# Expert rows of a top-2-of-8 mixture fetched and stored by indirect DMA, in place of one-hot matmuls

**Trace summary.** How to read it: one execution, slowest core, us unless ns; L and a number is a source line. 1 busy time by engine, 2 the same in 40 slices (tenths; PEclk the granted TensorE clock), 3 DMA queues, 4 the chain that set the end, 5 groups by cost and what they waited for, 6 DMA issues and landing times.

```text
span 1453.5 us, 18163 instructions
## 1 busy us (share of the span) xinstructions
PE 1376.2 (95%) x6295; PEld 1124.8 (77%) x6295; DVE 1218.3 (84%) x1287; ACT 868.1 (60%) x784; POOL 40.1 (3%) x34
## 2 busy tenths in 40 slices
PE   4798899999999999979999999999999999999994
PEld 1687778888878777778888888888888888888883
DVE  6999868888878757759899897998998989989986
ACT  1443364334464345356777777777777777777772
POOL 0026000000000000000000000000000000000000
PEclk8899999999999999969999999999999999999997
DMA  9997748999745845649999999999999999999941
GB/s 315 359 375 245 237 159 289 300 304 310 244 155 186 321 138 196 218 157 354 337 361 356 344 367 326 370 354 337 368 360 337 362 338 360 357 333 369 347 169 45
DMA packets 211825, 427.33 MB, mean 294 GB/s; under 512 B 13968, under 2 KB 53912, under 8 KB 211776
## 3 DMA queue, kind: packets, MB, share of 16 engines
q1 hardware_dynamic: 210960, 424.03, 82.9%
q0 software_dynamic: 816, 2.69, 0.8%
HBM read 425.64 MB, written 1.05 MB: 294 GB/s over the span
## 4 chain that ended last, share of the span: by engine, by line
PE 86%; DVE 8%; ACT 2%; issue 2%; SPq 1%; DMA 1%; DVEq 0%; ACTq 0%
PE bank L1664 11%; PE bank L1666 11%; PE bank L1665 11%; PE bank L1363 6%; PE bank L1365 6%; PE bank L1364 6%; PE bank L1688 6%; PE bank L1687 6%; PE bank L1686 6%; PE bank L1381 3%; PE bank L1383 3%; PE bank L1382 3%; PE bank L1645 2%; DVE acc L861 2%; DVE lo L838 2%
## 5 line engine op out<-in xcount | busy, mean ns | idle before, releaser
L1237 DVE TENSOR_TENSOR lo<-raw,hi 128x2048 fp32r<-128x2048 f32 x261 | 597.0, 2290 | 93.2 <-ACT hi L465 88.4
L465 ACT ACTIVATE hi<-raw 128x2048 fp32r<-128x2048 f32 x261 | 499.9, 1918 | 155.8 <-PE bank L1666 78.8
L1664 PE MATMUL bank<-hi,g_hi 128*128 128x512 f32 x704 | 279.0, 396 | 0.3 <-DVE g_lo L1249 0.3
L1666 PE MATMUL bank<-hi,g_lo 128*128 128x512 f32 x704 | 274.7, 390 | 0.0
L1665 PE MATMUL bank<-lo,g_hi 128*128 128x512 f32 x704 | 274.1, 389 | 0.0
L459 ACT ACTIVATE hi<-raw 128x2048 fp32r<-128x2048 f32 x92 | 175.8, 1917 | 161.0 <-PE bank L1365 92.1
L838 DVE TENSOR_TENSOR lo<-raw,hi 128x2048 fp32r<-128x2048 f32 x92 | 214.0, 2333 | 43.0 <-ACT hi L459 42.8
L1363 PE MATMUL bank<-hi,h_hi 128*128 128x512 f32 x496 | 201.4, 406 | 16.1 <-DVE h_lo L935 10.5
L1364 PE MATMUL bank<-lo,h_hi 128*128 128x512 f32 x496 | 196.0, 395 | 0.0
L1365 PE MATMUL bank<-hi,h_lo 128*128 128x512 f32 x496 | 195.8, 395 | 0.0
L861 DVE SCALAR_TENSOR_TENSOR acc<-raw,sc,acc 128x256 f32<-128x256 f32 x368 | 162.5, 513 | 8.7 <-DMA raw<-in_ada_w 8.7
(11 more groups left out here) (193 smaller groups left out, 1272.1 us busy)
## 6 DMA issues: line engine op xcount, KB each, us to landing
raw<-in_moe_w_gate_up SPq DMA_DIRECT2D x160, 1024.0 KB, 5.7
raw<-in_moe_w_down SPq DMA_DIRECT2D x88, 1024.0 KB, 6.1
raw<-in_ada_w SPq DMA_DIRECT2D x48, 1024.0 KB, 6.5
raw<-in_ret_w_in SPq DMA_DIRECT2D x24, 1024.0 KB, 6.2
raw<-in_ffn_w_gate_up SPq DMA_DIRECT2D x44, 512.0 KB, 4.8
raw<-in_sgu_w_in SPq DMA_DIRECT2D x16, 1024.0 KB, 14.5
raw<-in_moe_w_gate_up SPq DMA_DIRECT2D x32, 512.0 KB, 5.5
raw<-in_ffn_w_down SPq DMA_DIRECT2D x11, 1024.0 KB, 4.9
```

Of the source, the lines that this page charges most:

```text
L465: nc.scalar.activation(hi[w % SPLIT_RING][:], raw[k][:], copy).then_inc(split_hi, 1)
L1237: V.tensor_tensor(lo[w % SPLIT_RING][:], raw[k][:], hi[w % SPLIT_RING][:].bitcast(f32), ALU.subtract).then_inc(units_dve, 1)
L1664: mm(bank[b][:], gh, wh[:, cols], start=kt == 0, stop=False)
L1666: last = mm(bank[b][:], gl, wh[:, cols], start=False, stop=kt == KT - 1)
```

**Old kernel.**

| what | value |
|---|---|
| time, median of 3 | 1456.0 us |
| the profiled execution | 1455.25 us, span 1453.5 us |
| PE busy / DVE busy / ACT busy over the span | 95% / 84% / 60% |
| chain that ended last: PE / DVE / ACT | 86% / 8% / 2% |
| 128x2048 split on DVE (L1237) / on ACT (L465), mean | 2290 / 1918 ns |
| `m_sel` done on DVE; first `pick` starts; first expert matmul starts | 632.2; 635.97; 643.50 us |
| last expert matmul starts | 1429.51 us |
| `x_sb` done, last norm multiply done (DVE) | 1445.18, 1450.47 us |
| 1 MB expert load, median from issue to landing | 5.7 us |

**Reference program.**

```python
def moe_swiglu(h, w_router, b_router, w_gate_up, w_down):
    logits = (t @ w_router) + b_router            # t: (256, 1024), 8 experts
    top_v, top_i = lax.top_k(logits, 2)
    wts = jax.nn.softmax(top_v, axis=-1)
    gates = jnp.sum(jax.nn.one_hot(top_i, 8) * wts[..., None], axis=1)
    for e in range(8):                            # FFN_DIM = 2816
        g, u = jnp.split(t @ w_gate_up[e], 2, axis=-1)
        y = y + gates[:, e:e + 1] * ((jax.nn.silu(g) * u) @ w_down[e])
    return y
...
    x = x + g2 * moe_swiglu(h, ...)
return rmsnorm(x, final_norm_g)
```

**Patch.**

`xn` is written to device memory. A table there, filled by four indirect stores, gives for each expert and slot the token's row, and where its output goes. Except for the first expert, tokens are fetched by an indirect load of 512 KB and transposed by eight matmuls; except for the last, outputs are stored ungated by an indirect store of 512 KB into `y_rows`, which is zeroed at the start. At the end both rows of each token are read back, weighted, gated and added to `x_sb`; the last expert alone is scattered by matmul. The counting of tokens for the branch goes behind the slots, and each engine takes the branch before the last output's work, which stands in both arms.

```diff
+        xn_rows = nc.dram_tensor("xn_rows", (SEQ, D_MODEL), f32).ap()
+        table = nc.dram_tensor("table", (P * 2 * NE, 2), i32).ap()
+        y_rows = [nc.dram_tensor(f"y_rows{i}", (2 * SEQ + P, D_MODEL), f32).ap() for i in range(2)]
...
@@ ScalarE @@
-            def take_output(units):
+            def take_output(units, stored):
+                act.wait_ge(y_stored, stored)
                 act.wait_ge(units_pe, units + W_MOE)
                 for half in range(2):
-                    nc.scalar.activation(y_hi[:, 512 * half:512 * half + 512], bank[4 + half][:], copy).then_inc(y_out, 1)
+                    nc.scalar.activation(y_sb[:, 512 * half:512 * half + 512], bank[4 + half][:], copy).then_inc(y_out, 1)
...
@@ GpSimd @@
+            pool.wait_ge(xn_ready, 8)
+            pool.dma_start(xn_rows.rearrange("(c p) n -> p c n", p=P), xn[:, :, :]).then_inc(xn_stored, 16)
+            def zero_rows(i, zeroed):
+                nc.gpsimd.memset(yacc[:, :, :], 0.0).then_inc(yacc_zero, 1)
+                pool.wait_ge(yacc_zero, zeroed)
+                for part in range(2):
+                    pool.dma_start(y_rows[i][SEQ * part:SEQ * part + SEQ, :].rearrange("(c p) n -> p c n", p=P),
+                                   yacc[:, :, :]).then_inc(y_stored, 16)
+            def gather_rows(col):
+                pool.indirect_dma_start(out=xg[:], out_offset=None, in_=xn_rows,
+                                        in_offset=bass.IndirectOffsetOnAxis(ap=rows_of[:, col, 1:2].bitcast(u32), axis=0)) \
+                    .then_inc(xg_full, 16)
+            def store_rows(i, col):
+                pool.indirect_dma_start(out=y_rows[i],
+                                        out_offset=bass.IndirectOffsetOnAxis(ap=rows_of[:, col, 0:1].bitcast(u32), axis=0),
+                                        in_=y_sb[:], in_offset=None).then_inc(y_stored, 16)
+            def read_back(i, stored):
+                pool.wait_ge(y_stored, stored)
+                for c in range(NCH):
+                    pool.dma_start(rb[:, c, :, :], y_rows[i][0:2 * SEQ, :].rearrange("(r c p) n -> c p r n", r=2, p=P)[c]) \
+                        .then_inc(back_full[c], 16)
+            zero_rows(0, 1)
+            nc.gpsimd.memset(pick_t[0:1, 0, 0:2].bitcast(f32), 0.0).then_inc(y_out, 2)
+            pool.wait_ge(row_ready, 1)
+            for c in range(NCH):
+                for r in range(2):
+                    pool.wait_ge(table_full, 16 * (2 * c + r + 1))
+                    pool.indirect_dma_start(out=table, out_offset=bass.IndirectOffsetOnAxis(ap=row_at[:, c, r:r + 1], axis=0),
+                                            in_=own_row[:, c, r, :], in_offset=None).then_inc(table_full, 16)
+            pool.wait_ge(table_full, 80)
+            pool.dma_start(rows_of[:, :, :], table.rearrange("(p k) j -> p k j", p=P)).then_inc(rows_full, 16)
+            pool.wait_ge(rows_full, 16)
+            pool.wait_ge(xn_stored, 16)
+            pool.wait_ge(y_stored, 32)
+            gather_rows(2)
+            for e in range(NE - 1):
+                if e < NE - 2:
+                    pool.wait_ge(gathered, 2 * (e + 2))
+                    gather_rows(2 * (e + 2))
+                pool.wait_ge(y_out, 2 * (e + 1) + 2)
+                store_rows(0, 2 * e)
+            read_back(0, 32 + 16 * (NE - 1))
+            pool.wait_ge(most_done, 2)
+            n_most = pool.value_load(most_i[0:1, 0:1], min_val=0, max_val=SEQ)
...
@@ VectorE: slots, and the work moved behind them @@
+            link(V.scalar_tensor_tensor(out=slot[:, :, :], in0=bank[ADA_BANK][:, 0:16].rearrange("p (c e) -> p c e", c=NCH),
+                                        scalar=1.0, in1=m_sel[:, :, :], op0=ALU.add, op1=ALU.mult))
+            link(V.tensor_scalar(slot[:, :, :], slot[:, :, :], 1.0, None, ALU.subtract))
+            def output_weights():
+                dve.wait_ge(exp_done, 1)
+                link(V.tensor_scalar(wsel[:, :, 0], wts[:, :, 1], 1.0, None, ALU.add))
+                link(V.reciprocal(wsel[:, :, 0], wsel[:, :, 0]))
+                link(V.tensor_tensor(wsel[:, :, 1], wts[:, :, 1], wsel[:, :, 0], ALU.mult))
+                for r in range(2):
+                    ins = V.tensor_tensor(last_at[:, :, r], oh[:, r, :, NE - 1], wsel[:, :, r], ALU.mult)
+                link(ins)
+                link(V.reduce_sum(gate_last[:], last_at[:, :, :], AX.X))
+            def token_rows():
+                for r in range(2):
+                    ins = V.tensor_tensor(tok_pos[:, :, r, :], oh[:, r, :, :], slot[:, :, :], ALU.mult)
+                link(ins)
+                pos, over, to = (tok_at[:, i, :, :] for i in range(3))
+                link(V.reduce_sum(pos, tok_pos[:, :, :, :], AX.X))
+                link(V.tensor_scalar(over, pos, float(P), 1.0 - 2 * NE * P, ALU.is_ge, ALU.mult))
+                link(V.scalar_tensor_tensor(out=to, in0=topf[:, :, 0:2], scalar=2.0, in1=over, op0=ALU.mult, op1=ALU.add))
+                link(V.scalar_tensor_tensor(out=to, in0=pos, scalar=2.0 * NE, in1=to, op0=ALU.mult, op1=ALU.add))
+                V.tensor_copy(row_at[:, :, :], to).then_inc(row_ready, 1)
+            def most_tokens():
+                dve.wait_ge(most_done, 1)
+                link(V.reduce_max(most[:], bank[2][:, 0:8], AX.X))
+                V.tensor_copy(most_i[:], most[:]).then_inc(most_done, 1)
...
@@ VectorE: per expert @@
-            def scatter_add(n, c, col, b):
-                dve.wait_ge(scattered, n)
-                for half in range(2):
-                    cols = slice(512 * half, 512 * half + 512)
-                    last = V.scalar_tensor_tensor(out=yacc[:, c, cols], in0=bank[b + half][:],
-                                                  scalar=gates[:, c, bass.ds(col, 1)], in1=yacc[:, c, cols],
-                                                  op0=ALU.mult, op1=ALU.add)
-                last.then_inc(yacc_done, 1)
-                dve.wait_ge(yacc_done, n)
-            def output_lo(n):
-                dve.wait_ge(y_out, n * 2)
-                dve.wait_ge(g_ready, n * 2)
-                for half in range(2):
-                    cols = slice(512 * half, 512 * half + 512)
-                    last = V.tensor_tensor(y_lo[:, cols], bank[4 + half][:], y_hi[:, cols].bitcast(f32), ALU.subtract)
-                last.then_inc(y_split, 1)
...
-                    if u in (6, 10):
-                        c = (u - 6) // 4
-                        scatter_add(turn * NCH + (c + 1), c, e, 6)
-                    if u == 13:
-                        dve.wait_ge(pick_tr, one + 1)
-                        pick_tokens(e + 1)
+                    if u == 4 and picks:
+                        pick_tokens(NE - 1)
...
@@ VectorE: end @@
+            def add_rows(c, back, final):
+                dve.wait_ge(back_full[c], back)
+                a, b = rb[:, c, 0, :], rb[:, c, 1, :]
+                link(V.tensor_scalar(a, a, wsel[:, c, 0:1], None, ALU.mult))
+                link(V.scalar_tensor_tensor(out=a, in0=b, scalar=wsel[:, c, 1:2], in1=a, op0=ALU.mult, op1=ALU.add))
+                link(V.tensor_tensor(a, a, gate2[:], ALU.mult))
+                ins = V.tensor_tensor(x_sb[:, c, :], x_sb[:, c, :], a, ALU.add)
+                if final:
+                    ins.then_inc(x_ready, 1)
+                else:
+                    ins.then_inc(rows_added, 1)
+            def last_output(final):
+                for half in range(2):
+                    cols = slice(512 * half, 512 * half + 512)
+                    dve.wait_ge(units_pe, W_MOE + NE * FU)
+                    V.tensor_tensor(y_sb[:, cols], bank[4 + half][:], gate2[:, cols], ALU.mult).then_inc(y_gated, 1)
+                for half in range(2):
+                    cols = slice(512 * half, 512 * half + 512)
+                    dve.wait_ge(y_hi_ready, half + 1)
+                    V.tensor_tensor(y_lo[:, cols], y_sb[:, cols], y_hi[:, cols].bitcast(f32), ALU.subtract) \
+                        .then_inc(y_split, 1)
+                dve.wait_ge(rows_added, NCH)
+                for half in range(2):
+                    cols = slice(512 * half, 512 * half + 512)
+                    for c in range(NCH):
+                        dve.wait_ge(scattered, 2 * half + c + 1)
+                        ins = V.scalar_tensor_tensor(out=x_sb[:, c, cols], in0=bank[(6, 0)[c] + half][:],
+                                                     scalar=gate_last[:, c:c + 1], in1=x_sb[:, c, cols],
+                                                     op0=ALU.mult, op1=ALU.add)
+                        if final and half:
+                            ins.then_inc(x_ready, 1)
...
+                add_rows(c, 16, False)
             n_most = dve.value_load(most_i[0:1, 0:1], min_val=0, max_val=SEQ)
+            counts = seq[0], roots[0]
             with dve.If(n_most > P):
-                V.tensor_scalar(slot[:, :, :], slot[:, :, :], float(P), None, ALU.subtract).then_inc(slots_ready, 1)
```

(216 more changed lines are left out.)

103 lines of the change are left out of this document (66 added, 37 removed).

**Predicted.** The prediction took TensorE's matmuls to bound the expert stage: 1456 less 37.5 for the stage and 2 for its start gives 1416.5; it forecast 1417.5 us, range 1410 to 1436.

**Outcome.** Change in run time: -2.9%.

The kernel after takes 1414.49 us, the median of 4 runs (1413.22 to 1416.47), against 1456.57 us before. The ratio is 0.9713, 95% interval 0.9696 to 0.973. The profiled execution took 1416.47 us, the longest of the four, with a span of 1414.8 us.

The account below looks back on a forecast made before the run.

Parts of the forecast that it names:

- the experts' stage: All eight experts: length is the sum of TensorE's matmuls, so matmuls removed there save 37.5 us together.
- the entry: Start of the expert stage, a serial chain: fewer matmuls and slot operations bring the first pick about 2 us forward.
- the end: After the last matmul: expected unchanged, x complete about 15.5 us behind it, as before.
- scatter matmuls: Two groups of four matmuls in every expert, both 1.8 us, leave TensorE: 14.5 us over eight experts.
- gather matmuls: Each expert's token gather on TensorE, 3.5 us, goes: 28 us over eight, the useless one in the last expert included.
- 6 us of transposes: Cost set against the saved gather: eight transposes in seven experts, reckoned 0.9 us per eight, 6 us in all.
- one-hot transposes: Seven transposes of the one-hot pairs leave TensorE, saving about 1.4 us.
- VectorE isn't the limit: In the expert stage VectorE, busy 82.5 of 93 us, loses some 5 us per expert and doesn't become the limit.
- the hidden branch: At the kernel's end, the branch's 3.82 us on VectorE move ahead of the last output.
- two add-backs: VectorE, after the last splits and before its branch: four 1024-wide operations each, about 9 us together.
- The DMA, the loose step: Expert-stage transfers: 386 GB/s wanted, 387 seen; danger case about 340 GB/s, 105 us per expert, kernel near 1490 us.
- a full ring: Weight buffer of eleven units, about 30 us ahead at the stage's start, covers a deficit down to roughly 370 GB/s.

**Why the prediction was right, and where one step was loose.**

It forecast 1417.5 us and 1414.5 were measured, inside the range of 1410 to 1436. Its sum had 37.5 us for the experts' stage, 2 for the entry and nothing for the end; the traces show 38.7, 2.2 and 0.8, together 41.7 of the 42.1 us by which the medians differ. The 1 us between its sum (1416.5) and its forecast stood for nothing that it named.

**The main cause: matmuls taken off TensorE in the experts' stage.** The prediction summed 14.5 us of scatter matmuls, 28 us of gather matmuls less 6 us of transposes, and 1.4 us of one-hot transposes, and wrote 37.5 us; these terms add up to 37.9, or 37.6 with the transposes unrounded (6.3). The stage shrank by 38.7 us, from 786.2 to 747.6, with TensorE busy 93.0 of 93.0 us in a window on both sides. With the scatter's matmuls put back as ballast, into banks that nobody reads, the stage grew by 14.4 us; with the gather's back as well it grew by 39.6 us and the kernel took 1455.2 us against 1456.6 before, though everything else of the change stood. The eight transposes took 0.79 us rather than the 0.9 reckoned, which is 0.8 us over seven experts. The 0.4 us that remain of the difference these numbers don't resolve.

**VectorE isn't the limit.** The prediction said so from 82.5 busy us in 93. With VectorE's scatter work back alone, 24.5 us of busy time in all, the kernel took 1416.5 us, about 1 us more by the ratios, which is within the noise.

**The entry to the stage.** Forecast about 2 us; from the routing mask to the first expert matmul it is 2.2 us less (9.1 for 11.3), with two matmuls in place of five ahead of the slots.

**The end, unchanged.** The prediction held that the hidden branch would be paid for by two add-backs that VectorE does behind its last splits and ahead of its branch, so that the last output starts 9 to 10 us behind the last matmul. It started 8.05 us behind it, x was complete 14.8 us behind it (15.4 before), and the tail is 23.0 us where it was 23.8. Both halves are shown: the branch moved up alone in the kernel before took that from 1457.5 to 1453.3 us (ratio 0.9975), and the kernel after without the add-backs took 1406.1 us (ratio 0.9655 against 0.9713), 8.4 us less, though its output lacks the first seven experts. So the 3.8 us of the branch were a real gain, and work put in the same engine's path gave it back. The balance has a third term: the last output began 6.7 us later behind the last matmul than before (8.05 against 1.3) and was done 7.4 us sooner from there (6.8 against 14.1), because not only the branch (3.8 us) but also the two gatings and additions behind the scatter (4.9 us) no longer stand in it, while one gating of the output (1.4 us) was added. One thing the prediction left out: TensorE's 10.1 us of idleness in that gap ended in the lower clock, granted 1.00 before the gap (2.4 GHz) and 0.50 in the last scatter (1.2 GHz), whose later matmuls stepped by 0.43 us in place of 0.23. The Trainium skill (TensorE: Matmul & The Clock Gate, "Wait — 56ns, not 53.3ns?") gives 426.7 ns from start to start of a 512-column matmul at the low clock, with which this trace agrees, and 215.7 ns at the high one, where this trace has 227 ns for the float32r matmuls; here the trace's figure is the one to reckon with.

**The DMA, the loose step.** The prediction took 387 GB/s, the most seen in a loaded stretch, as the rate that the transfers could hold, against a demand of 386 per expert, and leaned on a full ring for the rest. It took an expert as 92.4 us, which its own terms don't give: 98.3 us before (786.2 over eight) less 4.7 is 93.6, and 93.5 were measured. The demand came out at 381 to 384 GB/s, and no engine waited for weights: loads landed after a median of 6.1 us in the stage where it had been 5.7. A seen rate isn't a ceiling: with eight more row stores per expert the transfers held 397 to 398 GB/s in windows of 100 us, loads landed after 15.1 us, and the kernel took 1440.0 us. So the edge lies 4% above what the kernel after asks for. At 397 an expert of 39.9 MB takes 100.5 us, 7 us over its 93.5, 42 us over six experts; 26 were lost, so the ring paid about 16 us, an estimate from these numbers. The prediction had credited it with 30, for all eleven slots; a likely reason, not measured by itself, is that units in flight or in the split are no reserve. The Trainium skill (DMA: Bandwidth & Descriptors, "Where 436 GB/s comes from") states 435 GB/s for the fabric and about 358 for one core's share of the memory, and has the second bind for transfers between the memory and SBUF; this case's 397, with one core at work, lies above that, and the measurement decides.

**What to carry to other kernels.**

Where one engine is busy in every window of a stage, price a change there by that engine's steps from start to start, and take the others' savings as zero; ballast put back on one engine at a time proves it. When a transfer replaces compute, compute the demand of the shorter period: here 4% of head room was left, and the ring paid for 16 us where its eleven slots promised 30. A branch or a fixed wait moved under an idle stretch pays only if nothing else is put ahead of it on the same engine: the add-backs of the rows, whose data had been back some 66 us before they ran (by about 1322 us), would have to go into its slack first; that wasn't tried.

**What was not expected of the hardware.**

- VectorE's first operation, which waits for the kernel's first load, started between 7.7 and 9.7 us into the span in six traces of kernels with the same head; between the traces before and after it makes up 2 of the 3 us by which the head differed.
- 512 KB of rows took 7.8 us (fetch) and 7.6 us (store) from issue to landing in the loaded stage, where a 1 MB weight load took 6.1; GpSimd's own time to issue one was 1.0 to 1.3 us, mostly.
- The same branch cost VectorE 3.82 us before and 2.62 us after. The Trainium skill (Runtime: NRT & Kernel Launch, "Instruction fetch mechanics") says that a taken branch whose target isn't in the window already fetched waits for a fetch; the runs show the time but not its reason.
